# Three chunks of a_out open at once, the last block gates three tiles later, and the first norm's scale computed under the products of p

### Which function is being tuned?

```python
def _rglru_mixer(u, w_in, conv_w, conv_b, w_r, b_r, w_i, b_i, lam, w_out):
    bn, s, _ = u.shape
    proj = u @ w_in
    xb, gate = proj[..., :LRU_WIDTH], proj[..., LRU_WIDTH:]
    xc = lax.conv_general_dilated(xb, conv_w[:, None, :], window_strides=(1,),
                                  padding=((CONV_W - 1, 0),),
                                  dimension_numbers=('NWC', 'WIO', 'NWC'),
                                  feature_group_count=LRU_WIDTH) + conv_b
    xblk = xc.reshape(bn, s, LRU_BLOCKS, LRU_BLOCK_W)
    r = jax.nn.sigmoid(jnp.einsum('bsnc,ncd->bsnd', xblk, w_r) + b_r).reshape(bn, s, LRU_WIDTH)
    i = jax.nn.sigmoid(jnp.einsum('bsnc,ncd->bsnd', xblk, w_i) + b_i).reshape(bn, s, LRU_WIDTH)
    log_a = -LRU_C * r.astype(jnp.float32) * jax.nn.softplus(-lam.astype(jnp.float32))
    a = jnp.exp(log_a)
    bterm = jnp.sqrt(-jnp.expm1(2.0 * log_a)) * (i * xc).astype(jnp.float32)
...
    _, h = lax.associative_scan(combine, (a, bterm), axis=1)
    y = h.astype(u.dtype) * jax.nn.silu(gate)
    return y @ w_out
...
        u = _rmsnorm(h, norm_pre[i])
...
        h = h + _rmsnorm(y, norm_post[i])
        h = h + jax.nn.sigmoid(h @ ple_w_gate[i]) * (p[i] @ ple_w_proj[i])
```

### What was edited?

The first three chunks of a_out are opened together, the third on the third set of banks. Their tiles for the first 12 of 16 input blocks come first (the first two chunks alternating, then the third), and only then the last four input blocks of each. The last block gates come after the sixth tile of a_out instead of the third. The fourth convolution starts 8 steps instead of 6 after the third block gates, and the products `gated` of that chunk move from 11 to 13 steps. The second chunk of the product with p goes to the third set of banks. The sums of squares of the first norm, its root and diagonal, and the row of scales become stages of their own, one and two steps behind the last tile of a_out, and the eight residual stages start two steps later. The norm `out` of the second block is left as it was. The dispatch of the new stages on VectorE and TensorE is left out here.

```diff
@@ -246,16 +246,24 @@
         gates_ri(c - 1)
         p.chunk("wide", "a_in", D + c * CHUNK, "u1", KT, evac=("gate", c))
 
-    p.chunk_pair(("wide", "a_out", 0, "g", KT), ("wide", "a_out", CHUNK, "g", KT), (("y", "1", 0), ("y", "1", 1)),
-                 by="a", between=((2, True), lambda: gates_ri(3)))
+    a_out = [p.open("wide", "a_out", c * CHUNK, "g", KT, s=2 if c == 2 else None, fresh=c == 0) for c in range(3)]
+    early, late = range(0, KT - 4, 2), range(KT - 4, KT, 2)
+    for i in early:
+        p.tiles += [Tile(a_out[c], i, 2, WCOLS) for c in range(2)]
+        if i == 4:
+            gates_ri(3)
+    p.tiles += [Tile(a_out[2], i, 2, WCOLS) for i in early]
+    for c in range(3):
+        p.tiles += [Tile(a_out[c], i, 2, WCOLS) for i in late]
+        p.evacuate(a_out[c], len(p.tiles) - 1, ("y", "1", c), "a")
     p.at(len(p.tiles), "load_p")
     p.at(len(p.tiles) + 3, "split_p")
     p.at(len(p.tiles) + 4, "load_sqrt")
-    p.chunk("wide", "a_out", 2 * CHUNK, "g", KT, evac=("y", "1", 2), by="a")
     p.chunk("wide", "a_out", 3 * CHUNK, "g", KT, evac=("y_last", "1"), by="a")
 
     for c in range(4):
-        p.chunk("wide", "ple_proj", c * CHUNK, "p", PLE // P, evac=("pp", c), by="a", fresh=c == 0)
+        p.chunk("wide", "ple_proj", c * CHUNK, "p", PLE // P, evac=("pp", c), by="a", fresh=c == 0,
+                s=2 if c == 1 else None)
 
     p.chunk_pair(("wide", "ple_gate", 0, "h", KT), ("wide", "ple_gate", CHUNK, "h", KT), (("ple", 0), ("ple", 1)), by="a")
     for c in range(2, 4):
@@ -376,16 +384,19 @@
         for n, stage in enumerate(("decays", "tanhs", "one_less", "root_m", "scans")):
             p.at(step + n + 1, stage, c)
         if c < 3:
-            conv(c + 1, 6)
+            conv(c + 1, 6 if c < 2 else 8)
         for b in range(2):
-            p.at(step + (11 if c < 3 else 6) + b, "gated", 2 * c + b)
+            p.at(step + (11, 11, 13, 6)[c] + b, "gated", 2 * c + b)
     elif name == "gate":
         p.at(step + 1, "silu", args[1])
     elif name == "gated":
         p.at(step + 1, "g_low", args[0])
     elif name == "y_last" and args[1] == "1":
+        p.at(step + 1, "y_sums", "1")
+        p.at(step + 1, "cols", "1")
+        p.at(step + 2, "y_row", "1")
         for j in range(KT // 2):
-            p.at(step + 2 * j, "residual1", j)
+            p.at(step + 2 + 2 * j, "residual1", j)
     elif name == "ple":
         c = args[1]
         for n, stage in enumerate(("finish_x", "split_x", "square_x")):
@@ -939,7 +950,8 @@
                         e.wait_ge(tile_done, step + 1)
                     square_buf_free(("last", phase, b))
                     square(("last", phase, b), flat(acc[s][b][:, :, :]))
-                cols(phase)
+                if phase == "out":
+                    cols(phase)
                 for b in range(2):
                     y_gained(s, b, 3, "norm_post" if phase == "1" else "gain1").then_inc(
                         evac_a.up("y_last", phase, b), 1)
...
@@ -1861,7 +1874,9 @@
                     e.wait_ge(evac_v.sem, evac_v.at(*chunk.after.freed_v))
                 if chunk.after is not None and chunk.after.freed_a and since_split(n, *chunk.after.freed_a[:-1]):
                     e.wait_ge(evac_a.sem, evac_a.at(*chunk.after.freed_a))
-                if chunk.set == 2:
+                if chunk.set == 2 and chunk.weight == "a_out":
+                    e.wait_ge(i_gated.sem, i_gated.at(3))
+                elif chunk.set == 2 and chunk.weight == "w_up":
                     e.wait_ge(o_lo_made.sem, o_lo_made.at(len(UNITS_ATTN) - 1))
 
             def operands(n, chunk, kt):
@@ -2042,7 +2057,7 @@
                 bank = 1 if key in ("1", "out") else 0
                 matmul(misc[bank][:, 0:T], ones[:, :], flat(rstd_diag[:, :, :]), True, True).then_inc(row_made.up(key), 1)
 
-            def y_last(phase):
+            def y_sums(phase):
                 e.wait_ge(summed.sem, summed.at(phase, 2, 1))
                 if phase == "1":
                     e.wait_ge(r_gated.sem, r_gated.at(3))
@@ -2051,7 +2066,6 @@
                     e.wait_ge(squared.sem, squared.at("last", phase, b))
                     ins = square_sums(1, tmp[2 + b], False, b == 1)
                 ins.then_inc(sums_made.up(phase), 1)
-                row(phase)
 
             def bias_rev():
                 e.wait_ge(tables_loaded, 48)
```

More of the change, by code:

```diff
@@ L1768, in vector_program @@
                     elif name == "y_last":
-                        cols(args[1])
+                        if args[1] == "out":
+                            cols(args[1])
                     elif name == "residual1":
@@ L2145, in tensor_program @@
                     elif name == "y_last":
-                        y_last(args[1])
+                        if args[1] == "out":
+                            y_sums("out")
+                            row("out")
+                    elif name == "y_sums":
+                        y_sums(*args)
+                    elif name == "y_row":
+                        row(*args)
                     elif name == "bias_rev":
```

### What did one profiled run look like?

How to read it: one execution, slowest core, us unless ns; L and a number is a source line. 1 busy time by engine, 2 the same in 40 slices (tenths; PEclk the granted TensorE clock), 3 DMA queues, 4 the chain that set the end, 5 groups by cost and what they waited for, 6 DMA issues and landing times.

```text
span 1945.8 us, 34517 instructions
## 1 busy us (share of the span) xinstructions
PE 1918.9 (99%) x15122; PEld 1848.0 (95%) x15122; DVE 1163.6 (60%) x1372; ACT 964.2 (50%) x1211; POOL 0.2 (0%) x4
## 2 busy tenths in 40 slices
PE   8999999999999999999999999999999999999997
PEld 8999999999999999999999999999988889998886
DVE  6777856765766766555656655675544445554554
ACT  6777655554445544444444445465444445444442
POOL 0000000000000000000000000000000000000000
PEclk9999999999999999999999999999999999999999
DMA  8566565666555666666666666466655566665553
GB/s 268 175 194 196 164 208 161 188 185 194 164 156 154 184 200 194 195 192 193 191 197 193 195 195 195 144 214 183 187 190 193 191 192 195 192 196 192 189 193 130
DMA packets 191606, 365.62 MB, mean 188 GB/s; under 512 B 11320, under 2 KB 17760, under 8 KB 191328
## 3 DMA queue, kind: packets, MB, share of 16 engines
q1 hardware_dynamic: 189728, 360.59, 60.5%
q10 hardware_dynamic: 1728, 2.83, 0.4%
HBM read 361.27 MB, written 2.11 MB: 187 GB/s over the span
## 4 chain that ended last, share of the span: by engine, by line
PE 95%; DVE 2%; ACT 1%; issue 1%; DMA 0%; DVEq 0%; ACTq 0%
PE acc L1845 91%; PE misc L1845 4%; DVE w_lo L1256 1%; ACT w_hi L798 1%; DVE hs L1383 0%; DVE xc L1349 0%; DMA stage<-in_a_in 0%; DMA vec<-in_vec 0%; PE misc L2133 0%; ACT t_buf L900 0%; ACT i_buf L886 0%; PE misc L2110 0%; ACT a_buf L895 0%; ACT L895 0%; ACT L886 0%
## 5 line engine op out<-in xcount | busy, mean ns | idle before, releaser
L1256 DVE TENSOR_TENSOR w_lo<-stage,w_hi 128x1024 fp32r<-128x1024 f32 (+1 forms) x681 | 828.4, 1220 | 697.0 <-ACT w_hi L798 696.3
L798 ACT ACTIVATE w_hi<-stage 128x1024 fp32r<-128x1024 f32 (+1 forms) x681 | 715.7, 1057 | 794.6 <-PE acc L1845 768.5
L1845 PE MATMUL acc<-u_hi,w_hi 128*128 128x256 f32 x3056 | 850.7, 278 | 9.4 <-DVE w_lo L1256 6.7
L1845 PE MATMUL acc<-u_lo,w_hi 128*128 128x256 f32 x3056 | 847.2, 277 | 0.0
L1845 PE MATMUL acc<-u_hi,w_lo 128*128 128x256 f32 x3056 | 847.1, 277 | 0.0
L1845 PEld LDWEIGHTS acc<-u_hi,w_hi 128*128 128x128 f32 x3056 | 575.1, 188 | 12.9 <-DVE w_lo L1256 6.7
L1845 PEld LDWEIGHTS acc<-u_hi,w_lo 128*128 128x128 f32 x3056 | 575.6, 188 | 0.0
L1845 PEld LDWEIGHTS acc<-u_lo,w_hi 128*128 128x128 f32 x3056 | 575.4, 188 | 0.1
L1845 PE MATMUL acc<-w_hi,hid_lo 128*128 128x512 f32 x512 | 201.7, 394 | 0.0
L1845 PE MATMUL acc<-w_lo,hid_hi 128*128 128x512 f32 x512 | 200.7, 392 | 0.0
L1845 PE MATMUL acc<-w_hi,hid_hi 128*128 128x512 f32 x512 | 198.7, 388 | 0.0
(11 more groups left out here) (229 smaller groups left out, 2080.7 us busy)
## 6 DMA issues: line engine op xcount, KB each, us to landing
stage<-in_w_up SPq DMA_DIRECT2D x128, 512.0 KB, 3.8
stage<-in_w_down SPq DMA_DIRECT2D x128, 512.0 KB, 4.4
stage<-in_w_in SPq DMA_DIRECT2D x104, 512.0 KB, 3.7
stage<-in_w_gate SPq DMA_DIRECT2D x96, 512.0 KB, 4.3
stage<-in_a_in SPq DMA_DIRECT2D x63, 512.0 KB, 4.4
stage<-in_w_branch SPq DMA_DIRECT2D x48, 512.0 KB, 4.6
stage<-in_a_out SPq DMA_DIRECT2D x32, 512.0 KB, 4.3
stage<-in_ple_gate SPq DMA_DIRECT2D x32, 512.0 KB, 4.1
```

The source lines that it names most:

```text
L798: e.activation(w_hi[:, buf, a:b], stage[:, slot, a:b], ACT.Copy).then_inc(w_hi_made.up(n, h), 1)
L1256: e.tensor_tensor(w_lo[:, buf, a:b], stage[:, slot, a:b], as32(w_hi[:, buf, a:b]), ALU.subtract).then_inc(w_lo_made.up(n, h), 1)
L1845: return e.matmul(o_, lhs, rhs, start=start, stop=stop, skip_group_check=True)
```

### How long did it take before?

| what | value |
|---|---|
| median of 3 runs | 1943.54 us |
| the profiled execution, its own time | 1947.96 us |
| its span in the profile | 1945.8 us |
| TensorE matmuls | 1918.9 us busy, 99% |
| VectorE | 1163.6 us busy, 60% |
| ScalarE | 964.2 us busy, 50% |
| mean DMA rate | 188 GB/s |
| mean granted TensorE clock | 0.996 |

### Faster or slower?

New time over old: 0.9974, so close to no change.

Over 20 runs the kernel after takes 1939.33 us in the median (1936.72 to 1944.73), the kernel before 1944.92 us in its 20 (1940.85 to 1949.2). The ratio is 0.9974 with a 95% interval of 0.9966 to 0.9981: about 5.0 us faster, between 3.7 and 6.6 us. The profiled execution of the kernel after has a span of 1941.8 us against 1945.8 us.

The account below looks back on a forecast made before the run. TensorE, 99% busy, was taken to bound the kernel; 2.3 + 1.8 + 1.0 + 1.3 = 6.4 us saved gave 1937.1 us, between 1930 and 1941, with a chance of 0.74 for faster by over 0.2%.

Parts of the forecast that it names:

- the wait for g: TensorE's wait for the low half of g: three more tiles, each 2.8 us, cover the 1.8 us missing, so it goes.
- The bank wait: TensorE's wait for the last gate chunk's evacuation: convolution taps two steps later give 2.5 us earlier start, covering 2.3 us.
- the way to the other side: Last gates' chain delays weight splits, residual has less lead: 8.4 us new waits against 6.4 gained, 1945.5 us; slower: 0.05.
- The wait of the norm: TensorE's wait for the norm's diagonal: root, reciprocal and diagonal run under p's second product, so 1.0 us goes.
- The clock behind it: Clock drop to 0.57 for most of 4 us behind the norm wait: should go with that wait, 1.3 us.
- The faster pace: Behind the g wait, 172 matmuls in 20 us against 178 before: possibly 2 us back up to 303 us, not counted.

### Why was the prediction right, and where it was not?

**The main cause.** The kernel is 5.0 us faster (3.7 to 6.6) because TensorE, which is busy 99% of the span, waits less between 190 and 345 us. Gaps between its matmuls of over 235 ns from start to start add up to 7.02 and 6.78 us (beyond the usual 113 ns each) in two traces of the kernel before, and to 2.15 and 2.14 us in two of the kernel after: 4.8 us less. The prediction counted four terms, three waits (2.3, 1.8 and 1.0 us) and a drop of the clock behind the last (1.3 us), 6.4 us in all, and gave 1937.1 us, with 1930 to 1941 as its range. Measured were 1939.33 us. Direction, place and kind of the gain hold; the terms for the wait for g and for the clock do not hold as put.

**The bank wait, 2.3 us: gone as said; what it is worth by itself is not shown.** This is TensorE's wait for the evacuation of the last gate chunk. With that evacuation ahead of the taps of the fourth convolution on VectorE, the gap at 206 us falls from 2.5 to 0.1 us. When the convolution alone was put back into the kernel after, the wait of 2.4 us came back, so its cause is shown. That kernel took 1940.01 us, by the ratios 0.6 us slower; from the spread of the runs the interval is an estimated -1 to 4 us, so neither nothing nor the whole 2.4 us is ruled out. In its trace the waits further on had shrunk from 1.83 to 0.54 us, but not by the bank wait alone: the clock fell right behind it and cost another 1.65 us, TensorE came 3.7 us later to them, and ScalarE's copy of g only 2.5 us later (at 251.33 instead of 248.86 us). In the trace of the kernel before with the norm part of the change, which is the kernel before up to this point, the same drop stands behind the same bank wait, and the waits from there to the one for g are 1.61 us, where the two traces of the kernel before, without the drop, have 2.97 and 3.11 us. So a loss of TensorE ahead of a wait for helpers is partly given back at that wait; this is shown for the loss by the clock. That the bank wait itself took something off the wait for g is only suggested: in the kernel before the chain of work that ended last runs from 169 us to the end of the g wait at 246.39 us through ScalarE, VectorE and one weight load, with no matmul in it. The prediction added its terms up without such a dependence.

**The wait for g, 1.8 us: gone by name, and turned into another.** The prediction let the last block gates and their chain run under three more tiles, and so counted the whole wait for the low half of g as won. The last but one pair of g is ready at 252.9 us and asked for at about 260.8 us (the last is ready at 255.8 us and asked for a tile later), so the six tiles of the third chunk do cover it, with 7.9 us to spare. Without the third chunk opened early, TensorE waited 10.6 us for it and the kernel took 1950.75 us, slower than before. But three waits for the weight split (the rounding of a weight tile on ScalarE and its remainder on VectorE) appear, 1.8 us with their restarts, where the kernel before has 3.0 us of waits in this part: 1.1 to 1.3 us gained. ScalarE in the kernel after, 240 to 256 us, and in the kernel before, 233 to 247 us, waits for VectorE's product for the copy of g equally long:

```profile
ACT g_hi L925 <- DVE tmp L1405: 7.7, 2, 5.8
```

```profile
ACT g_hi L914 <- DVE tmp L1393: 7.7, 2, 5.8
```

ScalarE stands 5.8 us at the copy of g, which needs VectorE's scan and the product behind it, and the rounding of the next weight tile stands behind that copy in its order and starts with no wait of its own:

```profile
248.86 0.63 ACT L925 ACTIVATE g_hi<-tmp 128x512 fp32r<-128x512 f32 x1 [5.77 <-DVE tmp L1405]
249.40 1.04 ACT L809 ACTIVATE w_hi<-stage 128x1024 fp32r<-128x1024 f32 x1
```

VectorE then makes the low part at 250.47 us, 1.23 us long, and TensorE goes on at 251.75 us:

```profile
250.47 1.23 DVE L1268 TENSOR_TENSOR w_lo<-stage,w_hi 128x1024 fp32r<-128x1024 f32 x1 [1.65 <-ACT w_hi L809]
251.62 0.68 DVE L1405 TENSOR_TENSOR tmp<-hs,y 128x512 f32<-128x512 f32 x1
252.22 0.68 DVE L1278 TENSOR_TENSOR g_lo<-tmp,g_hi 128x512 fp32r<-128x512 f32 x1
```

This is the second of the three waits; the third comes the same way behind ScalarE's next wait for a copy (1.9 us), and the first from VectorE's own order, where the low part at 247.03 us stands behind the scan of 2.44 us. The prediction named delayed weight splits as the way to the other side, but left them out of its sum; that is the step that made this term too large. The Trainium skill, page "PSUM — Partial Sum Buffer", section "Engine vs sequencer instructions", says that "ScalarE/VectorE/GpSimdE queues are strict FIFO"; the trace agrees, with a ready weight tile that waits out the 5.8 us behind the copy of g.

**The wait of the norm, 1.0 us: held.** The gap before the row of scales goes from 1.55 and 1.15 us (the second without its restart, which ran at the lower clock) to 0.19 us. With the norm part alone on the kernel before, the wait was gone too and 1942.08 us were measured, 1.7 us faster (0 to 3.5).

**The clock behind it, 1.3 us: not shown.** The prediction took the wait to be what brings the clock down. But with the norm part alone the wait was gone and the clock still fell, to 0.57 of 2.4 GHz for 4 us with 22 matmuls; so it did in the first trace of the kernel after, 0.65 with 24. What ran ahead of it each time were the 24 one-column matmuls that sum the squares of the norm and, before the change, a wait as well. In the second trace of the kernel after, the same program, it did not fall at all (35 matmuls in the same 4 us). The wait is thus not the condition; how often the drop comes in either kernel stays open, and with it whether the change saves part of this term on average. The mean granted clock of whole executions is 0.9948 over 24 runs of the kernel before and 0.9953 over 20 of the kernel after: an estimated 1.0 us less lost to the clock in the whole program, give or take 1.1 us. With 4 of those matmuls instead of 24 no drop was seen in one trace and 1933.74 us were measured, 5.6 us less, where the 20 matmuls are 2.2 us; the granted clock was 0.997 in 3 of its 4 runs, and in 1 of 20 of the kernel after. That speaks for these matmuls as the cause. It does not prove it, with four runs, and with one trace without a drop in the kernel after too.

**The faster pace: rightly left out of the sum.** The prediction saw 178 matmuls in 20 us ahead of the g wait and 172 behind it and let its range reach down in case this was the stall's trace. It is not: unchanged kernels show 172 in one trace and 179 in the next at the same place, and with the convolution put back 172 stood behind no wait for g. In the first trace of the kernel before the slower pace costs 2.1 us over the 475 matmuls from the g wait to the end of a_out and 3.3 us over the 735 from the row of scales to the end of the stretch. With the drop of the clock it explains why single traces of one kernel differ by 5 us in this stretch (211.93 and 206.68 us before, 204.95 and 200.25 us after); nothing shows it as a part of the gain.

### What carries over to other kernels?

Waits of the bounding engine for helpers need not add up: an engine that comes later to such a wait, for whatever reason, finds less of it left. Here a drop of the clock ahead of the wait for g cost 1.65 us, and the waits behind it were about 1.4 us shorter. Open further work between a late producer and its reader before the producer is put off, for without it the same move cost 10.6 us. Compare waits, not spans, when a change is worth a few us: here they agreed to about 0.2 us between two traces of one kernel, while the same stretch of the same kernel differed by 5 us. But look for a drop of the clock ahead of them first, as it makes them smaller.

### What was not expected of the hardware?

TensorE has two steady paces for the same 128x256 matmuls at full granted clock, 113.3 and 117.8 ns from start to start, and keeps one over hundreds of matmuls (475 and about 1000 here). The same program shows either behind the same disturbance; what chooses is open. The Trainium skill, page "TensorE: Matmul & The Clock Gate", section "Back-to-back issue gap", has the spacing set by weight load and matmul together; no run here shows that this makes the two paces.

The clock also fell behind a bank wait of 2.4 us in two traces (at 209 us, 0.57 over 4 us with 24 and 23 matmuls) and not in the two of the kernel before with the same wait. These are the two rows, of the kernel before with the norm part and of the kernel after with the convolution put back:

```profile
209.00:213.00 4.00, 4.00 (x24) 4.00 (x23) 4.00 (x8) 2.39 (x3) 0.00 (x0) 0.57 0.66 199
```

```profile
209.00:213.00 4.00, 4.00 (x23) 4.00 (x22) 4.00 (x7) 2.50 (x3) 0.00 (x0) 0.57 0.60 188
```
